# A bound on how much weight data is under way at once: at most 2 MB from the 14th slab on, in a decoder layer on eight cores

### What is the reference?

```python
mod = (c_act @ w_mod[l] + b_mod[l]).reshape(bsz, N_MOD, d)      # w_mod 1024 x 6144
h = modulate(rmsnorm(x, g_mix[l]), shift1, scale1)
z = h @ w_in[l]                                                 # w_in 1024 x 6144
u_a, v_a, x_b, bg_c, cg_c, h_c, gate_logits = split_cols(z)
y_a = gmlp_branch(gelu(u_a), gelu(v_a), ...) @ w_pa[l]          # each w_p 512 x 1024
y_b = pool_branch(x_b, pool_w[l], pool_scale[l]) @ w_pb[l]
y_c = conv_branch(bg_c, cg_c, h_c, conv_w[l]) @ w_pc[l]
g = sigmoid(gate_logits).reshape(bsz, seq, N_BRANCH, d)
merged = g[:, :, 0] * y_a + g[:, :, 1] * y_b + g[:, :, 2] * y_c
x = x + gate1[:, None, :] * (merged @ w_o[l])                   # w_o 1024 x 1024
h = modulate(rmsnorm(x, g_ffn[l]), shift2, scale2)
ab = h @ w_13[l]                                                # w_13 1024 x 5632
x = x + gate2[:, None, :] * ((silu(ab[..., :D_FF]) * ab[..., D_FF:]) @ w_2[l])   # w_2 2816 x 1024
return rmsnorm(x, g_final)
```

### What does the change do?

Ahead of slab n, from n = 13 on, SyncE also waits until an earlier slab has landed: the last one that no longer fits, together with all younger ones and slab n itself, into 8 rows (2 MB). With slabs of 4 rows that is slab n - 2; with slabs of 2 rows it is slab n - 4. The first 13 slabs, the ring and its places, the order of the stream and all consumers stay as they are.

```diff
+FIRST_CLOSE = 13
+OPEN_ROWS = 2 * KS
...
+        def slab_rows(n):
+            kind, _, _, rows = slabs[n]
+            return rows
+
+        def last_closed(n):
+
+            m = n - 1
+            under_way = slab_rows(n)
+            while under_way + slab_rows(m) <= OPEN_ROWS:
+                under_way += slab_rows(m)
+                m -= 1
+            return m
+
...
                 if n >= RING:

                     sp.wait_ge(*freed(n - RING))
+                if n >= FIRST_CLOSE:
+
+                    sp.wait_ge(*landed(*slabs[last_closed(n)][0:3]))
                 if kind == "mod":
```

### Where does the old version spend its time?

One profiled execution on the slowest core, in us unless ns is written; L12 is line 12 of the kernel. 1 busy time (PEld: TensorE's weight loads), 2 busy tenths in 40 slices (PEclk: granted clock), 3 DMA queues, 4 the chain that ended last, 5 costly groups with the idle time before them and its releaser, 6 DMA issues.

```text
span 303.7 us, 2681 instructions; the slowest of 8 cores (301.5 to 303.7 us)
## 1 busy us (share of the span) xinstructions
PE 219.4 (72%) x870; PEld 149.2 (49%) x870; DVE 225.4 (74%) x316; ACT 149.0 (49%) x194; POOL 18.5 (6%) x29
## 2 busy tenths in 40 slices
PE   4140096697978928589986539459999989869783
PEld 1130043255353626478765428347877656536452
DVE  0668626647286678787877699799999988788875
ACT  3000335060330625447985523927998877877620
POOL 2010101000012010020003000300000000010000
PEclk9999999599895985758999958759999999999999
DMA  7999999999999999999999999999999999999941
GB/s 182 286 346 340 334 343 337 345 333 331 344 343 341 330 356 332 339 325 353 336 338 336 327 323 344 333 340 340 334 343 338 340 332 333 338 319 330 282 193 35
DMA packets 14848, 97.00 MB, mean 319 GB/s; under 512 B 1649, under 2 KB 1905, under 8 KB 4210
## 3 DMA queue, kind: packets, MB, share of 16 engines
q1 hardware_dynamic: 14832, 96.82, 95.2%
q10 hardware_dynamic: 2, 0.01, 0.0%
HBM read 96.56 MB, written 0.26 MB: 319 GB/s over the span
## 4 chain that ended last, share of the span: by engine, by line
DMA 39%; PE 23%; DVE 20%; issue 13%; SPq 2%; ACT 2%; POOL 1%; POOLq 0%; DVEq 0%; ACTq 0%
DMA raw<-in_w_in 29%; DVE w_lo L501 13%; PE bank L763 12%; DMA raw<-in_w 10%; PE bank L727 6%; PE bank L788 4%; DVE raw L464 2%; SPq L295 2%; ACT w_hi L377 1%; POOL rstd L332 1%; DVE part L576 1%; PE bank L821 1%; DVE hidden L591 0%; ACT L404 0%; DVE h_hl L507 0%
## 5 line engine op out<-in xcount | busy, mean ns | idle before, releaser
L501 DVE TENSOR_TENSOR w_lo<-raw,w_hi 128x1024 fp32r<-128x1024 f32 x117 | 140.4, 1230 | 43.5 <-ACT w_hi L377 42.8
L377 ACT ACTIVATE w_hi<-raw 128x1024 fp32r<-128x1024 f32 x117 | 120.2, 1053 | 81.2 <-DMA raw<-in_w_in 58.4
L763 PE MATMUL bank<-w_hi,h_hl 128*128 128x512 f32 x168 | 77.9, 463 | 26.2 <-DVE w_lo L501 22.9
L763 PE MATMUL bank<-w_lo,h_hl 128*128 128x512 f32 x168 | 72.0, 428 | 0.0
L464 DVE SCALAR_TENSOR_TENSOR raw<-raw,c_act 128x1024 f32<-128x1024 f32 x48 | 57.3, 1236 | 12.2 <-DMA raw<-in_w_mod 12.0
L763 PEld LDWEIGHTS bank<-w_hi,h_hl 128*128 128x128 f32 x168 | 35.1, 209 | 46.4 <-issue 21.7
L727 PE MATMUL bank<-raw,h 128*128 128x512 f32 x64 | 36.9, 741 | 24.7 <-DMA raw<-in_w_in 24.7
L763 PEld LDWEIGHTS bank<-w_lo,h_hl 128*128 128x128 f32 x168 | 35.4, 211 | 6.1 <-issue 0.2
L727 PEld LDWEIGHTS bank<-raw,h 128*128 128x128 f32 x64 | 15.1, 243 | 44.6 <-issue 39.3
L788 PEld LDWEIGHTS bank<-stack,halves 128*128 128x128 f32 x232 | 31.7, 201 | 4.7 <-ACT halves L393 2.4
L788 PE MATMUL bank<-stack,halves 128*128 128x64 f32 x232 | 31.0, 280 | 0.8 <-ACT halves L393 0.7
(11 more groups left out here) (109 smaller groups left out, 124.0 us busy)
## 6 DMA issues: line engine op xcount, KB each, us to landing
raw<-in_w SPq DMA_DIRECT2D x27, 1024.0 KB, 25.0
raw<-in_w_in SPq DMA_DIRECT2D x24, 1024.0 KB, 30.5
raw<-in_w_mod SPq DMA_DIRECT2D x22, 1024.0 KB, 28.4
raw<-in_w_p SPq DMA_DIRECT2D x6, 1024.0 KB, 30.9
raw<-in_w SPq DMA_DIRECT2D x12, 512.0 KB, 21.2
raw<-in_w_o SPq DMA_DIRECT2D x4, 1024.0 KB, 27.7
raw<-in_w_mod SPq DMA_DIRECT2D x4, 512.0 KB, 15.6
early<-in_early SPq DMA_DIRECT2D x1, 721.0 KB, 12.3
```

What stands on the lines that cost most here:

```text
L377: nc.scalar.activation(w_hi[:, (p - 1) % SPLIT_RING, 0:rows * NB], weight("split", b, k, rows), ACT.Copy)\
L501: nc.vector.tensor_tensor(w_lo[:, at_i, 0:rows * NB], weight("split", b, k, rows), w_hi[:, at_i, 0:rows * NB].bitcast(fp32), ALU.subtract) ...
L763: ins = nc.tensor.matmul(total[b % 2][:, :], stationary(b, k0 + k), w[:, at_i, k * NB:(k + 1) * NB], start=i == 0 and k == 0 and w is w_hi ...
```

### What were the times without the change?

| | before |
|---|---|
| time, median of 3 (lowest to highest) | 305.42 us (305.23 to 306.96) |
| the profiled execution: its time, its span | 305.47 us, 303.7 us |
| spans of the 8 cores | 301.5 to 303.7 us |
| busy share: PE, DVE, ACT, POOL | 72%, 74%, 49%, 6% |
| HBM read | 96.56 MB, mean 319 GB/s over the span |
| share of the 16 DMA engines taken by the weight queue | 95.2% |
| chain that ended last, largest shares | DMA 39%, PE 23%, DVE 20%, issue 13% |

### What was expected?

The prediction took the weight stream to bound the kernel, at 337 to 338 GB/s. Minus 1 to 3 us at the end, plus 0 to 2 us of small gaps, gave 304.4 us, range 299.5 to 310.5.

### What happened to the run time?

Change in run time: +10.0%.

| | before | after |
|---|---|---|
| time, median of 4 (lowest to highest) | 305.76 us (305.23 to 306.96) | 337.22 us (335.99 to 341.83) |
| ratio, 95% interval | | 1.100 (1.096 to 1.105) |
| spans of the 8 cores | 301.5 to 303.7 us | 324.9 to 334.2 us |
| HBM rate over the span | 319 GB/s | 290 GB/s |
| issue to landing of a 1 MB slab (w_in, median) | 30.5 us | 7.1 us |

A forecast was written before the change was run, and what follows sets the result against it.

The forecast's parts named there:

- shorter queueing: Weight stream: a slab's issue to landing falls from 30.5 to about 6 us, by itself worth nothing.
- a round trip leaves about 1.5 us of slack: Weight stream: slab n, issued when n - 2 has landed, must begin moving within 3.1 us; about 1.5 us spare.
- the 128 KB store: Store in the profile before: 1.9 us from issue to landing, some 1.5 us of it taken as fixed.
- the scatter between the 16 DMA engines: Weight stream: may use up the 1.5 us of slack now and then; small gaps add 0 to 2 us.
- room to go faster when others pause: A lagging engine moves 25.6 GB/s in the tail, against 21.1 with all engines busy.
- fixed latency under load is nearer 3 us: Each of some 90 slabs loses 0.1 us: about 314 us; slower by over 1% had 0.24.
- the ragged end: Stream's end, 292 to 296 us: some engines lag 3 to 4 us; ending closer together saves 1 to 3 us.

### Why was the prediction wrong: the load left under way does not last as long as the reaction takes?

The forecast was 304.4 us (299.5 to 310.5), with 0.24 on slower by over 1%. Measured: 337.22 us, 10% slower.

**Main cause.** The weight stream bounds this kernel almost from start to end, and with a limit of 2 MB in slabs of 1 MB only one slab is still under way when the next may be issued. That slab is through before the next one is up to rate, so the stream has a hole at each go-ahead: 291 GB/s in place of 337 from 200 to 240 us, 3.5 us per slab in place of 3.1, 0.4 us for each of the 78 MB behind the 13th slab, 31 us. Three runs show it. A limit of 1 MB, which leaves nothing under way, took 449.22 us against 303.33. A limit of 3 MB, which leaves two slabs under way, took 302.96 us against the same 303.33. The same 2 MB limit in loads of 512 KB (even and odd partitions of a slab, rows of 8 KB), which leaves 1.5 MB under way, took 313.00 us against 305.04 for the same loads without a limit: three quarters of the loss is gone (8.0 us left of 31.5) with the bound unchanged.

**That the DMA stream bounds the kernel, and that shorter queueing is worth nothing by itself: right.** The time from issue to landing of a 1 MB slab fell from 30.5 to 7.1 us (about 6 was forecast) and nothing was gained; the chain that ended last became 80% DMA.

**That a round trip leaves about 1.5 us of slack: this is the step that failed.** It took the 128 KB store, 1.9 us from issue to landing, for the fixed part of a load, and 3.1 us for the time that the remaining slab lasts, and it gave the scatter between the 16 DMA engines 0 to 2 us in all. Each was off.
- The reaction is longer. With one slab at a time, a load shows next to no traffic for 0.9 us and a low rate for 1.1 us more, and its landing is seen 0.5 us after its bulk: 2.6 us with the 0.07 us that SyncE takes from a landing to the next issue, at a light load of the memory. With two slabs at a time one load was at rate 2.7 us after its issue and landed 1.8 us after its bulk: 4.6 us with the SyncE step (over 75 such loads the rate is back at 324 GB/s 3.0 us after an issue). The Trainium skill, "DMA: Bandwidth & Descriptors", section "Latency and other measured facts", gives about 0.6 us to the first byte of a queue that SyncE issues, and 2 us for an HBM access at high load against 0.2 on average. The measured time to a load's first packet is longer than the first figure, 0.97 us (median of 80 loads, one slab at a time); no trace here separates the second.
- The scatter comes with every slab. The 16 counts that report a landing lie 1.60 us apart with two slabs under way and 0.46 us with one (medians). That is part of the 1.8 us above, and about as long by itself as the whole slack that was counted on.
- The cover is shorter. 3.1 us per slab is the pace of the full stream, 337 GB/s. In the kernel after, the bulk of that load ran at 360 and 467 GB/s, and a slab alone on the queue at about 400, so 1.049 MB are through in about 2.6 us (estimate from these rates). The forecast counted "room to go faster when others pause" as a gain; it is also what empties the queue.

**The other way it could end, "fixed latency under load is nearer 3 us", about 314 us: the right mechanism, a quarter of the size.** 0.1 us per slab was taken, 0.4 us measured.

**That the ragged end would be worth 1 to 3 us: the end did get shorter, the gain did not come.** With the 3 MB limit, which ran at 341 GB/s from 200 to 240 us, the last low-rate stretches shrank from about 4 us to 2, and the time moved by a ratio of 0.9985 (0.9958 to 1.0013): the interval leaves room for 1.3 us, not for 2.

**What stays open.** Why the engines end a slab 1.60 us apart under load in place of 0.46: each engine's own pace would do it, and so would slower memory. The Trainium skill, "DMA: Bandwidth & Descriptors", section "Why a DMA increments its semaphore by 16 and not by 1", says that each engine's last descriptor adds 1, so the wait ends with the slowest engine. The trace agrees, with 16 counts for every load, and their spread accounts for most of the step from 0.5 to 1.8 us between bulk and landing; it does not name the engines, and releasing the next load at a part of the count was not tried. The 8 us that stay with 1.5 MB left under way would follow from the same balance (estimate: 1.573 million bytes at 400 GB/s last 3.9 us, under 4.6), but no run tests it. And the balance does not carry over to loads with rows of 4 KB: with 2 MB as the limit, 1.5 MB left and 512 KB loads of 4 KB rows the kernel took 338.62 us against 322.10 without a limit, and ran at 283 GB/s in place of 332 from 200 to 240 us. Why those need more under way is not known.

### What carries over to other kernels?

Where loads bound a kernel, a limit on what is under way is judged by what is left when the go-ahead comes, limit minus one load, divided by the rate of a burst (about 400 GB/s here), against the reaction under load (2.6 us at a light load, about 4.6 us at a full one here). Two loads of 1 MB left were enough, one was not, and leaving more gained nothing. This held for rows of 8 KB; loads with 4 KB rows needed more. Do not take the reaction from a small transfer. A large load alone on its queue gives a lower bound (2.6 us here), which by itself would still have passed the 2 MB limit; the scatter of the 16 counts under load comes on top. And read the rate, since the busy share stayed at 0.97 while 14% of the rate was gone.

### What did the runs show of the hardware?

- **Which partitions a load covers matters twofold.** Two loads of 64 adjacent partitions per slab ran at 223 GB/s and 442.80 us, with or without a limit; even and odd partitions, the same bytes and the same 8 KB rows, at 340 GB/s and 305.04 us. A packet of 8 KB took 606 ns with adjacent partitions and 309 ns with even and odd ones (medians). The unbounded kernel of even and odd parts (columns: from:to and length in us; busy us and count of TensorE, its weight loads, VectorE, ScalarE, GpSimd; TensorE's clock, DMA share, GB/s):

```profile
200.00:240.00 40.00, 37.84 (x178) 27.95 (x176) 37.96 (x44) 32.25 (x47) 0.00 (x0) 0.97 1.00 340
```

  The Trainium skill, "DMA: Bandwidth & Descriptors", section "Where 436 GB/s comes from", gives 16 ports into SBUF with 435 GB/s together. An estimate from this figure of the Trainium skill: half of the ports would be 218 GB/s, near the 223 measured. That 64 adjacent partitions reach only half of the ports is the reading that fits; no run counted ports.
- **Loads with rows of 4 KB cost 6.7%.** Slabs loaded as two halves of 4 KB rows, without a limit, took 322.10 us against 301.63. The loss lies early: from 20 to 40 us the rate was 283 GB/s where whole slabs had 338, from 40 to 160 us 310 to 324, and from 160 to 240 us 333 and 332, close to the 334 and 337 of whole slabs:

```profile
20.00:40.00 20.00, 0.77 (x2) 0.50 (x2) 14.85 (x26) 0.47 (x2) 0.80 (x2) 1.00 0.98 283
```

  It isn't the number of loads: about as many loads with 8 KB rows on even and odd partitions cost 0.5%. Whether the packets cost it or something behind them is open: SyncE's issues were also 24% of the chain that ended last, against 10% with even and odd partitions, and the 16 counts of a load lay 12.1 us apart (median) against 4.5.
- **The 16 counts of a landing come further apart the more is queued.** From the first to the last count of a whole slab, median: 0.46 us with a limit of 1 MB, 1.60 with 2 MB, 2.27 with 3 MB, 5.00 without a limit.
